# Block 0's product-key search moved into its w_q projection, with nine places for its weight pieces

**Profile.** How to read it: one execution, slowest core, us unless ns; L and a number is a source line. 1 busy time by engine, 2 the same in 40 slices (tenths; PEclk the granted TensorE clock), 3 DMA queues, 4 the chain that set the end, 5 groups by cost and what they waited for, 6 DMA issues and landing times.

```text
span 3410.4 us, 27702 instructions
## 1 busy us (share of the span) xinstructions
PE 1939.7 (57%) x9448; PEld 1071.2 (31%) x9448; DVE 2031.0 (60%) x4571; ACT 321.5 (9%) x777; POOL 2111.6 (62%) x2183
## 2 busy tenths in 40 slices
PE   7884766673783348665833368666834333334456
PEld 6774641453551115433611034322501000000011
DVE  1389847669637883574468863664487854443320
ACT  2211110012100010110100010111100000000000
POOL 0035637745546775676567775676577777777775
PEclk9896887885786569878867678777955566666669
DMA  7598989999999999999999999999999999999998
GB/s 240 168 323 298 376 324 401 387 394 345 341 361 396 375 377 395 400 409 401 378 398 397 409 395 395 404 410 401 377 409 396 394 410 409 409 409 410 409 409 340
DMA packets 442170, 1286.15 MB, mean 377 GB/s; under 512 B 39408, under 2 KB 157936, under 8 KB 442032
## 3 DMA queue, kind: packets, MB, share of 16 engines
q0 software_dynamic: 313344, 1140.99, 85.2%
q1 hardware_dynamic: 126224, 134.48, 11.7%
q10 hardware_dynamic: 2464, 8.91, 0.7%
HBM read 1274.50 MB, written 9.44 MB: 376 GB/s over the span
## 4 chain that ended last, share of the span: by engine, by line
DMA 31%; POOL 15%; PE 12%; DVE 12%; issue 6%; ACT 0%; POOLq 0%; ACTq 0%
DMA ring<-in_peer_v_dram,v_idx 21%; POOL ring L627 15%; DMA ring<-in_peer_u_dram,u_idx 7%; PE ps L1212 7%; DVE ring L895 5%; PE ps L1253 4%; DMA wbuf<-in_peer_w_q_dram 2%; DVE work L972 1%; DVE work L968 1%; DVE work L977 1%; DVE work L1159 1%; DVE work L1164 1%; DVE work L1166 1%; DVE work L1069 0%; DVE work L1137 0%
## 5 line engine op out<-in xcount | busy, mean ns | idle before, releaser
L895 DVE CUSTOM_DVE_ANT_0 ring<-ring,ps 128x1024 f32<-128x1024 f32 x1088 | 1299.5, 1217 | 890.4 <-DMA ring<-in_peer_u_dram,u_idx 875.2
L627 POOL DMA_INDIRECT ring<-in_peer_u_dram,u_idx x1088 | 1051.8, 967 | 873.7 <-PE ps L1212 255.1
L1212 PE MATMUL ps<-ring,spread 128*32 128x512 f32 x4352 | 866.7, 910 | 1139.3 <-DMA ring<-in_peer_v_dram,v_idx 1136.7
L627 POOL DMA_INDIRECT ring<-in_peer_v_dram,v_idx x1088 | 1058.0, 972 | 404.2 <-issue 298.8
L1253 PE MATMUL ps<-wbuf,actT 128*128 128x256 f32 (+1 forms) x2944 | 704.6, 400 | 77.8 <-DMA wbuf<-in_peer_w_q_dram 34.0
L1212 PEld LDWEIGHTS ps<-ring,spread 128*32 128x32 f32 x4352 | 178.0, 144 | 1724.2 <-issue 1714.8
L1253 PEld LDWEIGHTS ps<-wbuf,actT 128*128 128x128 f32 (+1 forms) x2944 | 562.0, 194 | 244.5 <-issue 143.8
L968 DVE MAX8 work<-work 128x8 f32<-128x128 f32 (+3 forms) x432 | 109.8, 322 | 63.6 <-ACT work L864 62.0
L972 DVE FIND_INDEX8 work<-work 128x8 uint32<-128x128 f32 (+3 forms) x432 | 133.5, 329 | 0.0
L697 ACT COPY spread<-weightT 128x16 f32<-128x16 f32 x64 | 14.1, 220 | 878.0 <-PE ps L1212 860.1
L895 DVE DVE_READ_ACCUMULATOR2_ANT hidden<- 128x1 f32 x1088 | 89.1, 82 | 0.0
(11 more groups left out here) (153 smaller groups left out, 1222.1 us busy)
## 6 DMA issues: line engine op xcount, KB each, us to landing
wbuf<-in_w_in_dram SPq DMA_DIRECT2D x55, 1024.0 KB, 17.4
wbuf<-in_peer_w_q_dram SPq DMA_DIRECT2D x40, 1024.0 KB, 17.2
wbuf<-in_w_out_dram SPq DMA_DIRECT2D x20, 1024.0 KB, 20.3
ring<-in_peer_u_dram,u_idx POOLq DMA_INDIRECT x1088, 10.1
ring<-in_peer_v_dram,v_idx POOLq DMA_INDIRECT x1088, 10.2
x_v<-x_scratch ACTq DMA_DIRECT2D x8, 512.0 KB, 6.3
out_dram<-x_v ACTq DMA_DIRECT2D x8, 512.0 KB, 6.6
x_in<-in_x_prompt_dram SPq DMA_DIRECT2D x7, 512.0 KB, 19.0
```

Source lines behind the costliest of these rows:

```text
L627: pool.indirect_dma_start(ring[:, at % RING, :], None, table, bass.IndirectOffsetOnAxis(ap=idx, axis=0)).then_inc(landed[at % RING], 16)
L895: ch.put(v_.tensor_tensor_reduce(out=row, in0=row, in1=ux_ps, scale=1.0, scalar=0.0, op0=ALU.mult, op1=ALU.add, accum_out=hidden[:, k:k + ...
L1212: mm = pe.matmul(ps[j:j + 32, B_ACC + c, :], spread[:, at:at + 32], tile[:, 512 * c:512 * c + 512], start=(t % 32 == 0), stop=(t % 32 == 3 ...
```

**Timings so far.**

| what | us |
|---|---|
| median of 3 runs | 3409.0 (3405.55 to 3412.61) |
| the profiled execution's own time | 3412.55 |
| its span | 3410.4 |
| busy: GpSimd / VectorE / TensorE / ScalarE | 2111.6 / 2031.0 / 1939.7 / 321.5 |

**Reference program.**

```python
def block(xblk):                                   # 128 tokens, D_MODEL = 1024
    q = (xblk @ w_q).reshape(128, 8, 2, 128)       # 8 heads, two halves
    s = einsum('thcd,hcnd->thcn', q, sub_keys)     # 128 keys in each half
    sv, si = top_k(s, 16)
    cand = sv[:, :, 0, :, None] + sv[:, :, 1, None, :]
    cidx = si[:, :, 0, :, None] * 128 + si[:, :, 1, None, :]
    top_s, pos = top_k(cand.reshape(128, 8, 256), 16)
    expert = take_along_axis(cidx.reshape(128, 8, 256), pos, axis=-1)
    g = softmax(top_s)
    hid = gelu(einsum('thkd,td->thk', u_table[expert], xblk))
    return einsum('thk,thkd->td', g * hid, v_table[expert])
```

**Change tried.** Block 0's first half of the search (pq transposes, key matmuls and their copies, top-k) is issued in the midst of the w_q products: the transposes after product 4, the key matmuls after product 5. The norms' transposes of blocks 1 and 2 move to products 2 and 6. The second half follows product 7, with its key matmuls behind the first w_in piece of blocks 1 and 2. The transposes of the experts stand after four of the eight early pieces in place of after all eight. The first 23 weight pieces go through nine places (three of the old ring, two in `wide`, four in `ring`) and are all issued ahead of the loads of the next blocks' rows and of the store of `x1`. The first gather waits for block 0's last pq copies too.

```diff
--- before.py
+++ after.py
@@ -56,6 +56,7 @@
 N_IN, N_OUT, N_Q = IN_W // WCOLS, D // WCOLS, 2 * PH * 128 // WCOLS
 PIECES = N_IN + N_OUT + N_Q
 WRING = 3
+WFIRST = 9
 EARLY = 8
 EARLY_LOADS = EARLY + 2
 UXBUF = 2
@@ -312,6 +313,9 @@
 
 
         early = ring[:, 2:5, :].rearrange("p r n -> p (r n)")
+        wfirst = ([wbuf[:, i] for i in range(WRING)]
+                  + [wide[:, i * KC * WCOLS:(i + 1) * KC * WCOLS].rearrange("p (k n) -> p k n", k=KC) for i in range(2)]
+                  + [ring[:, i:i + 2, :].rearrange("p r (k n) -> p (r k) n", n=WCOLS) for i in (5, 7, 9, 11)])
         x_of = {0: ring[:, 0, :]}
         act_of = {0: ring[:, 1, :].rearrange("p (k t) -> p k t", t=P)}
         proj_of, pq_of = {0: early[:, 0:IN_W]}, {0: early[:, 0:HC * P]}
@@ -393,7 +397,7 @@
         cache_in = sem("cache_in")
         keys_in = sem("keys_in")
         x_landed = [sem(f"x_landed{g}") for g in range(3)]
-        w_landed = [sem(f"w_landed{i}") for i in range(WRING)]
+        w_landed = [sem(f"w_landed{i}") for i in range(WFIRST)]
         x1_stored = [sem(f"x1_stored{g}") for g in range(3)]
         sample_packed = sem("sample_packed")
         x1_in = sem("x1_in")
@@ -479,9 +483,17 @@
                 self.eng.wait_ge(*self.last)
 
         following = PHASES[1][0]
-        early_h = {3: 0, 6: 1}
+        assert len(following) == 2
         order = gather_order()
         gathers = {n: kind for kind, n in order.items()}
+
+        def w_place(grp, n):
+
+            if grp == 0:
+                return wfirst[n % WFIRST], w_landed[n % WFIRST], 16 * (n // WFIRST + 1)
+            i = n % WRING
+            before = len(range(i, PIECES, WFIRST)) + (grp - 1) * len(range(i, PIECES, WRING))
+            return wbuf[:, i], w_landed[i], 16 * (before + n // WRING + 1)
 
         def await_tile(eng, kind, n):
 
@@ -498,7 +510,7 @@
             def load_piece(blocks, n):
 
                 b0, G = blocks[0], len(blocks)
-                m = n - WRING
+                m = n - (WRING if b0 else WFIRST)
                 if m < 0 and b0:
                     sp.wait_ge(q_done, N_Q * b0)
                 elif 0 <= m < N_IN:
@@ -507,7 +519,8 @@
                     sp.wait_ge(out_done, N_OUT * b0 + (m - N_IN + 1) * G)
                 elif m >= 0:
                     sp.wait_ge(q_done, N_Q * b0 + (m - N_IN - N_OUT + 1) * G)
-                sp.dma_start(wbuf[:, n % WRING], w_piece(n)).then_inc(w_landed[n % WRING], 16)
+                place_of, landed_at, _ = w_place(0 if b0 == 0 else 1, n)
+                sp.dma_start(place_of, w_piece(n)).then_inc(landed_at, 16)
 
             def stream(blocks, ns):
 
@@ -583,10 +596,12 @@
                         half = slice(HD * e, HD * e + HD)
                         sp.dma_start(state_s[half, :, :], old[e]).then_inc(cache_in, 16)
                 if b0 == 0:
-                    stream(blocks, range(N_IN))
+                    for n in range(PIECES):
+                        load_piece(blocks, n)
                     for b in following:
                         load_x(b)
-                    stream(blocks, range(N_IN, PIECES))
+                    sp.wait_ge(x1_ready, N_OUT)
+                    sp.dma_start(x1_dram[0, :, :], x_of[0]).then_inc(x1_stored[place(0)], 16)
                     stream(following, range(EARLY_LOADS))
                 elif blocks == PHASES[1][0]:
                     stream(blocks, range(EARLY_LOADS, PIECES))
@@ -633,6 +648,7 @@
                     if b == 0 and k == 0:
                         pool.wait_ge(first_experts, 1)
                         pool.wait_ge(x1_stored[place(0)], 16)
+                        pool.wait_ge(pqT_ready, 4)
                     if k == (SLOTS // 2 if b == 0 else 0):
                         pool.wait_ge(expert_ready, 2 * b + 1)
                         if b == SAMPLE:
@@ -737,6 +753,19 @@
                 for i in range(2):
                     act.wait_ge(h_tr, 2 * b + i + 1)
                     ch.put(copy(act_of[b][:, 4 * i:4 * i + 4, 0:T], four(i, T)), hT_ready)
+
+            def q_bank(b, i):
+                return i % 2 if b == 0 else i
+
+            def pq_copied(b, first, T):
+                for i in (first, first + 1):
+                    act.wait_ge(pq_tr, 4 * b + i + 1)
+                    ch.put(copy(pqT[:, 4 * i:4 * i + 4, 0:T], four(q_bank(b, i), T)), pqT_ready)
+
+            def sims_copied(b, first, T):
+                for i in (first, first + 1):
+                    act.wait_ge(sims_done, 4 * b + i + 1)
+                    ch.put(copy(sims[0:T, 4 * i:4 * i + 4, :], four(q_bank(b, i), P)[0:T]), sims_ready)
 
             def projected(blocks, pieces):
 
@@ -849,26 +878,32 @@
                         act.wait_ge(q_done, N_Q * b0 + m + 1)
                         ch.put(copy(pq_of[b][0:rows(b), p * WCOLS:(p + 1) * WCOLS],
                                     ps[0:rows(b), 2 + m % 2, 0:WCOLS]), q_ready)
-                        if b == 0 and m in early_h:
-                            h_copied(early_h[m], following[early_h[m]])
+                        if b == 0 and m == 2:
+                            h_copied(0, following[0])
+                        if b == 0 and m in (4, 7):
+                            pq_copied(b, 2 * (m // 7), P)
+                        if b == 0 and m == 5:
+                            sims_copied(b, 0, P)
+                        if b == 0 and m == 6:
+                            h_copied(1, following[1])
                 for g, b in enumerate(blocks):
                     T = rows(b)
                     th.step("peer", g)
                     if b:
                         act.wait_ge(expert_ready, 2 * b)
-                    for i in range(4):
-                        act.wait_ge(pq_tr, 4 * b + i + 1)
-                        ch.put(copy(pqT[:, 4 * i:4 * i + 4, 0:T], four(i, T)), pqT_ready)
-                    for i in range(4):
-                        act.wait_ge(sims_done, 4 * b + i + 1)
-                        ch.put(copy(sims[0:T, 4 * i:4 * i + 4, :], four(i, P)[0:T]), sims_ready)
-                    if b == 0:
-                        projected(following, range(EARLY - 2))
+                        for i in (0, 2):
+                            pq_copied(b, i, T)
+                        for i in (0, 2):
+                            sims_copied(b, i, T)
+                    else:
+                        projected(following, range(1))
+                        sims_copied(b, 2, T)
+                        projected(following, range(1, 4))
                     th.step("peer", g, 0.85)
                     act.wait_ge(gdiff_ready, b + 1)
                     ch.put(nc.scalar.activation(best_v[0:T, :, :], best_v[0:T, :, :], ACT.Exp), gexp_ready)
                     if b == 0:
-                        projected(following, range(EARLY - 2, EARLY))
+                        projected(following, range(4, EARLY))
                 th.rest()
 
 
@@ -1120,7 +1155,7 @@
                         if ticks[0] % 4 == 0:
                             th.step("peer", g, 0.1 + 0.6 * ticks[0] / (5 * (HC + PH)))
 
-                    dve.wait_ge(sims_ready, 4 * b + 4)
+                    dve.wait_ge(sims_ready, 4 * b + 4 if b else 2)
                     if b >= UBUF:
                         dve.wait_ge(dots_done, u_before(b - UBUF) + u_slots(b - UBUF))
                         dve.wait_ge(weight_ready, b - UBUF + 1)
@@ -1129,6 +1164,8 @@
 
                     for h0, h1 in ((0, PH // 2), (PH // 2, PH)) if b == 0 else ((0, PH),):
                         H, c0, c1, e0, e1 = h1 - h0, 2 * h0, 2 * h1, TOPK * h0, TOPK * h1
+                        if b == 0 and h0:
+                            dve.wait_ge(sims_ready, 4)
                         top16(sims[:, c0:c1, :], top_v[:, c0:c1, :], top_i[:, c0:c1, :], T, 2 * H, tick)
                         ch.settle()
                         ch.put(v_.tensor_copy(top_f[0:T, c0:c1, :], top_i[0:T, c0:c1, :]))
@@ -1231,6 +1268,22 @@
                 for i in range(2):
                     transposed(i, T, lambda c: h_nat[0:T, (4 * i + c) * P:(4 * i + c + 1) * P], 4, h_tr)
 
+            def q_bank(b, i):
+                return i % 2 if b == 0 else i
+
+            def pq_transposed(b, first, T):
+                pe.wait_ge(q_ready, N_Q * b + 2 * (first + 2) if b == 0 else N_Q * (b0 + G))
+                for i in (first, first + 1):
+                    transposed(q_bank(b, i), T, lambda c: pq_of[b][0:T, (4 * i + c) * P:(4 * i + c + 1) * P], 4, pq_tr)
+
+            def similar(b, first, T):
+                for i in (first, first + 1):
+                    pe.wait_ge(pqT_ready, 4 * b + (first + 2 if b == 0 else 4))
+                    for c in range(4 * i, 4 * i + 4):
+                        mm = pe.matmul(ps[0:T, q_bank(b, i), (c % 4) * P:(c % 4 + 1) * P], pqT[:, c, 0:T],
+                                       keysT[:, c, :], start=True, stop=True)
+                    mm.then_inc(sims_done, 1)
+
             def project(blocks, grp, pieces):
 
```

(51 more changed lines are left out.)

**Estimate beforehand.** The prediction took the hand-over from block 0 to phase 1 to be bound by TensorE's in-order queue. The `u_x` copy's move from 216.65 to 230, +13.4 us and not won back, gave 3422 us, range 3406 to 3432.

**Effect.** The edit hardly moved the run time (+0.41%).

| | before | after |
|---|---|---|
| median | 3407.0 us (3403.6 to 3412.6, 10 runs) | 3422.3 us (3413.7 to 3425.5, 9 runs) |
| ratio | | 1.0041, 95% interval 1.0031 to 1.0051 |
| span of the profiled execution | 3410.4 us | 3425.1 us |

The change makes the kernel slower by 0.41%, about 14 us; the two medians lie 15.3 us apart. The work is the same: 1286.15 MB moved, VectorE busy 2031.6 us, GpSimd 2111.5 us.

What follows compares the result with a forecast made beforehand.

Steps and rivals of the forecast that it cites:

- The search starts earlier, by 10 us: Block 0's search: with half the similarities after the sixth w_q product, copied at 144.5, MAX8 starts 10 us before 154.46.
- TensorE stands about 15 us for the experts: Hand-over: after eight products done near 186, TensorE waits about 15 us for block 0's experts and transposes at 201.
- The copy of `u_x`, and with it all dots, go from 216.65 to 230: ScalarE at the hand-over: this copy, which opens all dots, stands behind the remaining products' copies; +13.4 us.
- A slow clock behind the wait, up to 3 us: TensorE after its wait for the experts: the clock may fall, adding up to 3 us more.
- The old wait for a weight piece may vanish: TensorE at the hand-over: the kernel before's 3.12 us wait may go, set against the possible clock loss.
- the DMA engines have room at the hand-over: Hand-over from block 0 to phase 1: TensorE's in-order queue binds, while the DMA engines have room; no size given.
- Nine places end no wait: Weight loading: the nine weight places end no wait that the prediction could find; no gain counted.
- Ring places filled early hold only prefetch and don't repay: Gathers behind the hand-over: ring places filled early don't repay the shift, as VectorE is full at DMA share 0.83.
- The shift is not won back: Gather phases after the hand-over: fed by the same chain, they don't recover a late hand-over, here +13.4 us.
- VectorE is full behind the hand-over: Stretch behind the hand-over: VectorE is busy 19.90 of 20 us, so early-filled ring places can't repay the shift.
- The path to the other side: Dots and gathers follow the experts and keep their 10 us to the end: 3399 us; faster by over 0.2% 0.12.
- Sum: Whole kernel: the hand-over comes 230 - 216.65 = +13.4 us later, giving 3422 us; slower by over 0.2% 0.72.

**Why the prediction was right, and where its terms were off.**

**Main cause.** The kernel got slower by 0.41% (3422.3 us against 3407.0) because TensorE, whose instructions run in order, now stops in the middle of the next blocks' first projection to wait for block 0's experts. It stood there 11.92 us, and 4.09 us more for the first weight piece of that projection: 16.0 us of waits, where the kernel before had one of 3.12 us. The difference, 12.9 us, is close to the 12.3 us by which the stretch from block 0's second norm to block 1's attention grew (136.1 against 123.9 us). Smaller differences go either way: slower products behind the waits (1.5 us more in all), shorter small waits (1.8 us less), a quicker first w_q product (1.5 us less); so the agreement is good to a microsecond or two and no better. While TensorE stood and then caught up, no dot of block 0 could start, and GpSimd, its 14 tiles full, issued no gather for 43.17 us, where before it paused for 18.08. With the expert transposes moved back behind all eight early pieces, the kernel took 3417.4 us (ratio 1.0016) and the stretch fell by 8.0 us; with that placement alone put into the kernel before, TensorE stood 28.59 us and the kernel took 3437.0 us (ratio 1.0062). With the placement undone and the first weight pieces loaded earlier as well, the kernel took 3408.3 us (ratio 0.9995). So the placement cost about 8 us of the stretch and the late first weight pieces about 6 (128.2 against 122.0 us), and the earlier search gave back about 2 (122.0 against 123.9): counted from the norm, the experts came 12.8 us earlier in that last kernel and the attention 1.8. In it TensorE still stood 4.03 us for ScalarE, whose copies stood behind an Exp that waits for the search; that order was part of the change and was not undone.

**The search starts earlier, by 10 us.** Right in kind; it was 14.6 us (139.82 against 154.46). The copy of the first w_q product came at 118.40 in place of 120.82, partly because the product started 0.9 us earlier, behind a norm 1.7 us earlier, partly because it took 5.2 us and not 6.7; that is 2.4 of the 4.7 us by which the search was earlier than forecast (139.82 against 144.5). The rest lies in the steps from that copy to the search, which took 21.4 us and not the 23.7 of the forecast: five products at 3.45 us, two transposes of 1.04 us and key matmuls of 1.95 us, whose first copy began before the last of them was done. A kernel with code unchanged up to that point had the norm 2.8 us earlier than the kernel before, so such differences are not the change's.

**TensorE stands about 15 us for the experts.** It stood 11.92 us. Its eight products ended at 184.5, near the 186 predicted; the experts came at 196.2 and not at 200.8, so the term was 3.1 us too large: the search was 4.6 us earlier than reckoned, the eight products 1.5.

**The copy of `u_x`, and with it all dots, go from 216.65 to 230.** They went to 227.17: +10.5 us, not +13.4. The order is as predicted: ScalarE works off the copies of the eight remaining products first. This is why experts that were ready 14.6 us earlier opened nothing earlier.

**A slow clock behind the wait, up to 3 us.** In the 6.00 us behind the wait the granted clock was 0.60 and one product took all of them; then it was 1.00 again. The fourteen products took 50.88 us, against 48.61 for fourteen at full clock in the kernel before: 2.3 us. The 3.12 us wait before had cost 3.1 (granted clock 0.55 over the next 6.6 us; two products in 10.13 us, against 7.07).

**The old wait for a weight piece may vanish.** It did, but another of 4.09 us took its place ahead of the first w_in piece, with 2.3 us of slow product behind it, and this one was not in the sum. The piece is ordered when the last w_q product is done, and the work that used to cover its loading had been moved forward. The prediction also held that the DMA engines have room at the hand-over. That was misread: in the kernel before, their share was 1.04 to 1.06 from 195 to 213 us, and only from 213 us on was it 0.42.

**Nine places end no wait.** Right: with three places put back the kernel took 3422.7 us (ratio 1.0032, interval overlapping 1.0031 to 1.0051) and the stretch from norm to attention was the same within 0.1 us.

**Ring places filled early hold only prefetch and don't repay.** They did not repay the shift, but the way it was put undersells them. With the first gather delayed by 28 us in a kernel that was otherwise level with the one before (0.9995), the ratio rose to 1.0047: the fourteen gathers then ran into the last weight pieces, TensorE had two more waits, of 3.45 and 3.30 us, with slow products behind them, and three pieces took 33.2 us instead of 21.0. The last two of those pieces took 17.9 and 23.1 us from issue to landing, where the last but one had taken 5.2. Filled early, the ring leaves the DMA engines room for the weights later. The page "DMA: Bandwidth & Descriptors" of the Trainium skill, section "Queues, rings and completion order", says that each DMA engine serves in turn the queues that have work for it; the profile has the gathers on one queue (q0, software) and the weights on another (q1, hardware), and the longer landings of the weights beside gathers, 17.9 and 23.1 us against 5.2, agree with that sharing, though no run here isolates the turn-taking.

**The shift is not won back.** Right in these two traces. At the cast of block 1's expert indices it stood at 9.4 us, and at that of block 7's, at 2568 us, at 13.6. The reason given, that VectorE is full behind the hand-over, was read from one stretch (19.90 of 20 us) which looks the same in the kernel after, 10 us later; no run tests it for the rest of the kernel. The path to the other side, that dots and gathers would keep the search's gain to the end, failed at its first step, since the dots did not follow the experts.

**Sum.** Predicted 3422 us, measured 3422.3 us. The closeness is partly luck: the term for the copy of `u_x` was 3 us too large, the median of the kernel before was 2 us lower over ten runs than over the first three, and the other way the two traces drift apart by some 4 us more between the hand-over (10.5 us) and the end (14.7 us), for which I have no cause; single executions of the kernel before lay up to 15 us apart (3402.3 to 3417.5).

**What to carry to other kernels.**

When a result is made ready earlier, look for what its consumer stands behind on its own in-order engine: here the experts came 14.6 us earlier and the dots 10.5 us later. Put an instruction that waits behind as much independent work as its producer needs; eight products (27.6 us) ahead of the wait were too few, sixteen left no wait for the experts. When work is moved out of a gap, check what load the gap was covering, and order that load as soon as its place is free.

**What the runs showed of the hardware.**

In these traces the waits of TensorE of 3.1 to 28.6 us at the hand-over cost more than their length, and the surcharge did not grow with the length. Busy time by stretch of the kernel before, around its 3.12 us wait (columns: stretch, its length, busy time of PE, PEld, DVE, ACT and POOL, granted TensorE clock, DMA share, GB/s):

```profile
195.00:203.00 8.00, 8.00 (x38) 6.79 (x36) 7.76 (x36) 1.84 (x3) 4.68 (x5) 1.00 1.04 398
203.10:206.20 3.10, 0.00 (x0) 0.02 (x1) 3.03 (x3) 0.56 (x3) 0.00 (x0) 0.88 1.04 397
206.30:212.90 6.60, 6.60 (x17) 5.32 (x18) 5.17 (x9) 0.00 (x0) 0.00 (x0) 0.55 1.06 368
213.00:216.00 3.00, 3.00 (x16) 2.64 (x15) 0.00 (x0) 0.30 (x1) 0.00 (x0) 1.00 0.42 135
```

The granted clock was 1.00 ahead of the wait, 0.55 on average, close to the lower of its two levels (1.2 GHz of 2.4), for the first product behind it, and 1.00 again from the next on. The products behind this wait took 3.1 us longer than as many at full clock. It was 2.3 us behind the wait of 11.92 us, and 1.4 us behind the longest, of 28.59 us, where fourteen products took 50.04 us against 48.61; behind the waits of 3.3 to 4.2 us of the other kernels it was 1.5 to 2.9 us.

Around the hand-over a weight piece of 1 MB that had neither gathers nor another piece ahead of it landed 5.0 to 5.5 us after its issue. Beside a run of gathers it took up to 27.7 us.
